# A hybrid decoder layer on one core: the last expert's gate and up products ahead of the last but one's down product

## The chip, the core and the metric

The kernel runs on one core of a Trainium2 chip. Five engines work side by side: TensorE (matmuls, PE in the profile, its weight loads PEld), VectorE (DVE), ScalarE (ACT), GpSimd (POOL) and SyncE (SP, which here issues nearly all transfers). They meet only in semaphores. The metric is the device time of one execution in microseconds, from runs that are not profiled; the profile is of one further execution.

## The reference

One step of a decoder layer for 512 prompt tokens and 32 sampled tokens, 544 rows of 1,024 floats, all in 32-bit floats. Mixing (gated spatial units and sparse attention) comes first and is not touched by the change. What matters here is the mixture of experts at the end:

```python
for e in range(N_EXPERTS):                                  # 16 experts
    h = jax.nn.silu(xt @ w_gate[e]) * (xt @ w_up[e])        # 1024 -> 512
    y = y + combine[:, e:e + 1] * (h @ w_down[e]).astype(jnp.float32)   # 512 -> 1024
...
y_prompt = _rms(xp, final_norm_g)
```

Each token goes to two experts of 16; `combine` holds their weights, zero for the others.

## The kernel before, in words

Each expert gets only the rows of its tokens. Experts are sorted by their number of tokens into places n = 0 to 15, and each place has a fixed capacity (`CAPS`, line 64): place 13 holds 96 rows ("middle"), places 14 and 15 hold 64 ("light"). If a capacity does not do, a flag leads to a slow branch at the end (`more != 0`), which the given inputs do not take.

The weights of an expert are three slabs of 2 MB (w_gate, w_up, w_down). SyncE issues their loads on one queue, in a fixed order (lines 618 to 679), each as soon as its buffer is free; each of the three has three buffers. At the end the order is: down 13, gate 14 and up 14 in their turns, then down 14 (four pieces), gate 15, up 15 (two halves), down 15 (four pieces). Behind them stand the loads of the 512 prompt rows for the final sum, issued once GpSimd's last scatter-add has landed, then the 32 sampled rows, which go to a buffer that the down weights of place 14 used and so wait until expert 14's down product has ended, then the stores of the output.

TensorE works one expert in these steps:
- `turn_of(n)` turns the gathered rows (line 1294); ScalarE and VectorE evict them.
- `first_of(n)` is gate and up (`light_gate_up`, line 1348): 16 pairs of matmuls, gate weights waited for at line 1357, up weights below it; for the last expert the first half of up is waited for on its own.
- ScalarE makes the silu (line 1971), VectorE multiplies it with up into `h_light` (`multiplied`, line 2723).
- `light_turned(n)` (line 1376) turns `h_light` on TensorE into a bank of its own; VectorE copies it to `hT_light` (`split_columns`, line 2739).
- `last_of(n)` is the down product (`light_down`, line 1385), four steps f of two matmuls each; ScalarE (line 1998) and VectorE (line 2765) evict its two halves, scaled (`y_out`).

The helper `mm` records all matmuls under line 705. TensorE's queue is in order: what stands behind a wait does not start. The order is written out by hand at lines 1536 to 1603. In the loop, `first_of(n)` comes ahead of `last_of(n - 1)`, so that the matmuls of a later expert lie beside the evictions of an earlier one; at its end stand

```python
            last_of(E - 2)
            first_of(E - 1)
            more = te.value_load(ints[0:1, 80:81], min_val=0, max_val=1)
```

and then, in both branches, `light_turned(E - 1)` and `last_of(E - 1)`. After that one-hot matmuls spread the rows of the last two experts over the tokens and add rows read back from memory (`own_rows`, `last_experts_spread`); VectorE and ScalarE do the final norm. ScalarE and VectorE have the order of their own work written out in `experts` (lines 2000 and 2782).

Of the kernel before, what the change touches and what calls it, by code (L numbers as in the profile page):

```python
# [25 lines left out]
P = 128  # L26
# [30 lines left out]
E, EH = 16, 512  # L57
# [3 lines left out]
LIGHT_CAP = 64  # L61
# [18 lines left out]
def is_tiny(n):  # L80

    return cap_of(n) == TINY_CAP
# [95 lines left out]
def hybrid_layer(nc, t, o):  # L178
# [5 lines left out]
    with ExitStack() as ctx:  # L184
# [122 lines left out]
        he = [qf[:, 512 * k:512 * (k + 1)].rearrange("p (f n) -> p f n", f=FE) for k in range(2)]  # L307
        sg = [qf[:, 1024 + 512 * k:1024 + 512 * (k + 1)].rearrange("p (f n) -> p f n", f=FE) for k in range(2)]
        hT_light = qf[:, 512:768]
        sg_light = qf[:, 1536:1792]  # L310
        h_light = qf[:, 1792:2048]
        hT_tiny, sg_tiny, h_tiny = qf[:, 512:640], qf[:, 1536:1664], qf[:, 1792:1920]
# [390 lines left out]
        def _(te):  # L703
            def mm(out, lhsT, rhs, start=True, stop=True):
                return nc.tensor.matmul(out, lhsT, rhs, start=start, stop=stop)  # L705
# [670 lines left out]
            def light_turned(n):  # L1376

                te.wait_ge(sem("hl_ready"), split_before(n) + 1)
                after(te, "y_out0", n - 1)
                after(te, "y_out1", n - 1)  # L1380
                for c in range(2):
                    ins = nc.tensor.transpose(pb[5 + 2 * (n % 2)][:, P * c:P * c + P], h_light[:, P * c:P * c + P], ident)
                ins.then_inc(sem("hl_turned"), 1)

            def light_down(n):

                te.wait_ge(sem("h_ready"), n + 1)
                if n < E - 1:
                    te.wait_ge(sem("wd_in%d" % (n % 3)), DOWN_LOADS[n % 3] * (n // 3 + 1))
                after(te, "y_out0", n - 1)  # L1390
                after(te, "y_out1", n - 1)
                wv = down_slots[n % 3]
                for f in range(FE):
                    if n == E - 1:
                        te.wait_ge(sem("wd_last%d" % f), 16)
                    q, c = divmod(f, 2)
                    for d in range(2):
                        ins = mm(pb[4 + 2 * (n % 2)][64 * d:64 * d + 64, :], hT_light[:, P * c + 64 * q:P * c + 64 * q + LIGHT_CAP],
                                 wv[f][:, W * d:W * d + W], f == 0, f == FE - 1)
                        if f == FE - 1:  # L1400
                            ins.then_inc(sem("y_mm"), 1)
# [123 lines left out]
            def last_of(n):  # L1525

                if is_tiny(n):
                    tiny_down(n)
                elif is_light(n):
                    light_down(n)  # L1530
                elif is_split(n):
                    middle_down(n)
                else:
                    down(n, n, n % 2, n // 2, cap_of(n), True)
# [11 lines left out]
            for n in range(2, E - 1):  # L1546
# [6 lines left out]
                    light_turned(n)  # L1553
                elif is_split(n):
                    middle_turned(n)
            last_of(E - 2)
            first_of(E - 1)
            more = te.value_load(ints[0:1, 80:81], min_val=0, max_val=1)

            def own_rows(i, n):  # L1560

# [32 lines left out]
                    last_expert_spread(i, n, own and i == 2)  # L1594

            with te.If(more == 0):
                light_turned(E - 1)
                last_of(E - 1)
                own_rows(2, 1)
                last_experts_spread(True)  # L1600
            with te.Else():
                light_turned(E - 1)
                last_of(E - 1)
                te.wait_ge(sem("y_out0"), E)
                te.wait_ge(sem("y_out1"), E)
                for b in range(1, PASSES):
                    for r in range(TILES):
                        tokens_in_slots(r, TILES * b)
                    weights_in_slots()
                te.wait_ge(sem("slots_ready"), 1 + 2 * PASSES)  # L1610
                with te.Fori(1, PASSES) as b:
                    expert_units(b, gate_up, te, down, rows_turned)

                te.wait_ge(sem("y_out0"), PASSES * E)
                te.wait_ge(sem("y_out1"), PASSES * E)
                last_experts_spread(False)
# [3 lines left out]
        def _(act):  # L1620
# [340 lines left out]
            def silu(n):  # L1961

                par = n % 2
                act.wait_ge(sem("g_mm"), n + 1)
                after(act, "h_ready", n - 1)
                cap = cap_of(n)
                if cap == TINY_CAP:
                    A(sg_tiny, pb[2][:, 0:128], ACT.Silu).then_inc(sem("silu"), 1)
                    return
                if cap == LIGHT_CAP:  # L1970
                    A(sg_light, pb[2][:, 0:256], ACT.Silu).then_inc(sem("silu"), 1)
                    return
                if cap == MIDDLE_CAP:
                    A(sg_middle, pb[2][:, 0:384], ACT.Silu).then_inc(sem("silu"), 1)
                    return
                A(sg[par][:, :, 0:cap], pb[2][:, :].rearrange("p (f n) -> p f n", f=FE)[:, :, 0:cap], ACT.Silu).then_inc(sem("silu"), 1)

            def y_out(n):
                act.wait_ge(sem("y_mm"), 2 * n + 1)
                if n not in (E - 2, E - 1):  # L1980
                    after(act, "y_added", 16 * adds_to(n - 1))
                cap = cap_of(n)
                par = n % 2
                if cap == TINY_CAP:
                    for d in range(2):
                        ins = A(ye[par][0:TINY_CAP, 256 * d:256 * d + 256], pb[4 + 2 * par][32 * d:32 * d + TINY_CAP, 0:256],
                                ACT.Copy, scale=slot_w_low[32 * d:32 * d + TINY_CAP, n:n + 1])
                    ins.then_inc(sem("y_out0"), 1)
                    return
                if cap == MIDDLE_CAP:  # L1990
                    A(ye[par][0:64, 0:512], pb[4 + 2 * par][0:64, :], ACT.Copy, scale=slot_w[0:64, n:n + 1])
                    act.wait_ge(sem("y_mm"), 2 * n + 2)
                    for d in range(2):
                        ins = A(ye[par][64:MIDDLE_CAP, 256 * d:256 * d + 256], pb[5 + 2 * par][32 * d:32 * d + MIDDLE_CAP - 64, 0:256],
                                ACT.Copy, scale=slot_w_rest[32 * d:32 * d + MIDDLE_CAP - 64, n:n + 1])
                    ins.then_inc(sem("y_out0"), 1)
                    return
                A(y_to(n)[:, 0:512], pb[4 + 2 * par][0:cap, :], ACT.Copy, scale=slot_w[0:cap, n:n + 1]).then_inc(sem("y_out0"), 1)

            def experts(b):  # L2000

                if b:
                    rows_out(E * b)
                for n in range(E * b, E * b + E - 1):
                    silu(n)
                    rows_out(n + 1)
                    if n == 1:
                        act.wait_ge(sem("slots_ready"), 3)
                    if n > E * b:
                        y_out(n - 1)  # L2010
                y_out(E * b + E - 2)
                silu(E * b + E - 1)

            experts(0)
            act.wait_ge(sem("flag_ready"), 1)
# [59 lines left out]
        def _(dve):  # L2075
# [656 lines left out]
            def split_columns(n):  # L2732

                dve.wait_ge(sem("hl_turned"), split_before(n) + 1)
                dve.wait_ge(sem("y_mm"), 2 * n if same_kind(n) else 2 * n - 2)
                if is_tiny(n):
                    ins = V.tensor_copy(hT_tiny, pb[5 + 2 * (n % 2)][:, 0:128])
                elif is_light(n):
                    ins = V.tensor_copy(hT_light, pb[5 + 2 * (n % 2)][:, 0:256])
                else:  # L2740
                    ins = V.tensor_copy(hT_middle, pb[5 + 2 * (n % 2)][:, 0:384])
                ins.then_inc(sem("h_ready"), 1)
# [39 lines left out]
            def experts(b):  # L2782

                if b:
                    rows_out(E * b)
                if b == 0:
                    placed_tables()
                    overflow_flag()
                for n in range(E * b, E * b + E - 1):
                    rows_out(n + 1)  # L2790
                    multiplied(n)
                    if n == 0:
                        placed_weights()
                        dve.wait_ge(sem("slots_ready"), 3)
                    if n > E * b:
                        y_out(n - 1)
                    if is_split(n):
                        split_columns(n)
                    if n == 1:
                        last_expert_rows()  # L2800
                y_out(E * b + E - 2)
                multiplied(E * b + E - 1)
                if b == 0:
                    split_columns(E - 1)

            experts(0)
            more = dve.value_load(ints[0:1, 80:81], min_val=0, max_val=1)
# [289 lines left out]
```

## Time and profile before

| | |
|---|---|
| runs, not profiled | 705.33, 705.59, 709.66 us; median 705.59 |
| profiled execution, span from first to last instruction | 710.8 us (its time beside that is not given) |
| TensorE busy | 666.5 us, 94% of the span |
| VectorE, ScalarE, GpSimd busy | 255.8, 200.0, 142.7 us |
| mean granted TensorE clock | 0.987 |
| DMA | 185.51 MB, mean 261 GB/s |
| chain that ended last, by line | TensorE line 705: 70%; transfers of w_down: 6%; SyncE line 483: 4% |

A busy TensorE says little by itself, as its share is an average over stages: in the last 110 us, the experts, the transfers move 320 GB/s, more than the mean. What bounds the end is read from the chain of waits, from the timeline of the stretch, from the time between the issue of a transfer and its landing, and from the granted clock. All times below are microseconds from the start of the span.

### The profile page before, as it was taken

The page shows a single profiled execution, that of the slowest core. Times are in us where ns is not written, and L with a number is a line of the kernel's source. Part 1 is how long each engine was busy: PE and PEld are TensorE (multiplying, and loading weights), DVE is VectorE, ACT ScalarE, POOL GpSimd, SP SyncE. Part 2 cuts the span into 40 slices and gives each one's busy share as a digit, 9 for nine tenths or more (in the row PEclk, how much of TensorE's full clock was granted, in tenths as well). Part 3 has the DMA queues.
Part 4 walks back from the last instruction along what each step waited for, and adds up shares of the span by engine and source line. Part 5 has one row for each costly group of instructions (what it writes and reads, how often), then busy time and mean ns, then how long its engine had stood idle before and what let it go on. Part 6 is the DMA issues. An engine that isn't in the chain of part 4 may idle for free.

```text
span 710.8 us, 14926 instructions
## 1 busy us (share of the span) xinstructions
PE 666.5 (94%) x5488; PEld 422.2 (59%) x5488; DVE 255.8 (36%) x817; ACT 200.0 (28%) x515; POOL 142.7 (20%) x226
## 2 busy tenths in 40 slices
PE   4999999999999788999999999999999999798795
PEld 2486497847746355557544557766685856365442
DVE  4148220136524765775233656102111111110216
ACT  4110212103122793476432532111112011111204
POOL 0405007130044086600000111012111112020000
PEclk9999999999999999999999999999999999999998
DMA  9996138063379276700498269999999999999973
GB/s 337 375 347 199 67 129 298 15 225 119 123 239 332 82 195 162 240 1 16 172 395 349 82 257 339 387 379 373 382 380 397 364 385 371 377 392 383 360 274 138
DMA packets 57145, 185.51 MB, mean 261 GB/s; under 512 B 9115, under 2 KB 31292, under 8 KB 50922
## 3 DMA queue, kind: packets, MB, share of 16 engines
q1 hardware_dynamic: 44938, 152.01, 56.8%
q0 software_dynamic: 11936, 32.35, 15.0%
q8 instruction: 45, 0.74, 0.4%
q14 instruction: 34, 0.28, 0.1%
q10 hardware_dynamic: 192, 0.13, 0.1%
HBM read 172.18 MB, written 14.45 MB: 263 GB/s over the span
## 4 chain that ended last, share of the span: by engine, by line
PE 77%; DMA 9%; SPq 6%; DVE 5%; ACT 2%; issue 2%; DVEq 0%; ACTq 0%
PE ps L705 70%; DMA ring<-in_w_down_dram 6%; SPq L483 4%; PE ps L954 2%; DMA ring<-in_cmp_pages_dram 1%; SPq L443 1%; PE ps L1294 1%; DMA ring<-in_w_in_dram 1%; PE ps L1138 1%; PE ps L801 1%; PE ps L981 1%; ACT tabs L1767 1%; PE ps L1058 0%; DVE vnr L2369 0%; DVE xr L2365 0%
## 5 line engine op out<-in xcount | busy, mean ns | idle before, releaser
L705 PE MATMUL ps<-ring,xr 128*128 128x512 f32 (+3 forms) x640 | 140.1, 416 | 9.6 <-DMA ring<-in_w_in_dram 9.6
L705 PEld LDWEIGHTS ps<-ring,xr 128*128 128x128 f32 (+1 forms) x640 | 68.9, 152 | 72.9 <-issue 59.9
L705 PE MATMUL ps<-ring,vnr 128*32 128x128 f32 (+1 forms) x1152 | 77.6, 322 | 1.1 <-DMA ring<-in_w_up_dram 0.7
L705 PE MATMUL ps<-ring,work 128*32 128x128 f32 (+2 forms) x512 | 71.9, 369 | 0.0
L443 POOL DMA_DIRECT2D ring<-in_sel_pages_dram x96 | 51.6, 538 | 92.0 <-issue 57.0
L705 PEld LDWEIGHTS ps<-ring,vnr 128*32 128x32 f32 (+1 forms) x1152 | 53.8, 122 | 25.1 <-issue 7.8
L705 PE MATMUL ps<-ring 128*128 128x128 f32 (+1 forms) x512 | 60.2, 279 | 1.9 <-DMA ring<-in_cmp_pages_dram 1.9
L3002 POOL DMA_INDIRECT x_rows<-kvn,qbd x14 | 20.6, 1471 | 200.7 <-DVE kvn L2759 61.2
L705 PEld LDWEIGHTS ps<-ring 128*128 128x128 f32 x512 | 59.1, 191 | 2.4 <-DMA ring<-in_cmp_pages_dram 2.1
L705 PE MATMUL ps<-ring,qT 128*32 128x256 f32 (+2 forms) x320 | 54.5, 501 | 6.0 <-DMA ring<-in_w_down_dram 5.5
L2687 DVE TENSOR_TENSOR vnr<-ps,vec 128x256 f32<-128x256 f32 (+3 forms) x15 | 7.7, 514 | 133.7 <-PE ps L1294 133.7
L443 POOL DMA_DIRECT2D ring<-in_cmp_pages_dram x64 | 34.8, 544 | 81.2 <-PE ps L705 54.4
L705 PEld LDWEIGHTS ps<-ring,work 128*32 128x32 f32 (+1 forms) x512 | 33.5, 130 | 25.5 <-issue 24.1
L1767 ACT ACTIVATE tabs<-tabs,rt 128x128 f32<-128x128 f32 (+3 forms) x64 | 35.2, 555 | 18.6 <-DVE rt L2222 18.5
L705 PEld LDWEIGHTS ps<-ring,qT 128*32 128x32 f32 (+2 forms) x320 | 20.2, 131 | 34.0 <-issue 30.3
L1958 ACT ACTIVATE vnr<-ps,vec 128x64 f32<-128x64 f32 (+3 forms) x60 | 15.0, 333 | 78.5 <-PE ps L1294 78.5
L2222 DVE CUSTOM_DVE_ANT_0 tabs<-ps,tabs 128x128 f32<-128x128 f32 (+3 forms) x64 | 28.1, 488 | 14.7 <-PE ps L705 13.9
L954 PEld LDWEIGHTS ps<-cst,tabs 128*128 128x128 f32 x160 | 17.6, 143 | 12.0 <-issue 7.2
L954 PE MATMUL ps<-cst,tabs 128*128 128x128 f32 x160 | 22.6, 284 | 1.8 <-ACT xr L1777 0.9
L705 PE MATMUL ps<-xr,kvn 128*64 128x128 f32 (+2 forms) x264 | 22.9, 310 | 0.3 <-DVE xr L2325 0.3
L705 PE MATMUL ps<-vnr,ring 128*128 128x128 f32 x192 | 21.8, 275 | 0.0
L705 PEld LDWEIGHTS ps<-vnr,ring 128*128 128x128 f32 x192 | 21.6, 192 | 0.0
(426 smaller groups left out, 823.1 us busy)
## 6 DMA issues: line engine op xcount, KB each, us to landing
ring<-in_w_gate_dram SPq DMA_DIRECT2D x11, 2048.0 KB, 26.2
ring<-in_w_down_dram SPq DMA_DIRECT2D x10, 2048.0 KB, 34.1
ring<-in_w_up_dram SPq DMA_DIRECT2D x9, 2048.0 KB, 29.7
xr<-in_w_gate_dram SPq DMA_DIRECT2D x5, 2048.0 KB, 33.3
tabs<-in_w_up_dram SPq DMA_DIRECT2D x5, 2048.0 KB
ring<-in_cmp_pages_dram SPq DMA_DIRECT2D x64, 128.0 KB, 5.3
ring<-in_cmp_pages_dram POOLq DMA_DIRECT2D x64, 128.0 KB, 5.4
ring<-in_w_in_dram SPq DMA_DIRECT2D x3, 2048.0 KB, 9.0
```

The source lines that it names most:

```text
L443: eng.dma_start(dst[:, 256 * j + part.start:256 * j + part.stop], table[bass.ds(page, 1), :, part].rearrange("o p n -> (o p) n")).then_inc ...
L483: sp.dma_start(dst, src).then_inc(sem(name), 16)
L705: return nc.tensor.matmul(out, lhsT, rhs, start=start, stop=stop)
L801: ins = nc.tensor.transpose(bank[:, 128 * m:128 * m + rows], src, ident[0:rows, 0:rows])
L954: ins = nc.tensor.transpose(pb[4 + g][:, at:at + P], prob[s % 3][:, g, n * k + P * m:n * k + P * m + P], ident)
L981: ins = nc.tensor.transpose(pb[7][:, P * h:P * h + P], oT[pair % 2][:, P * h:P * h + P], ident)
L1138: ins = nc.tensor.transpose(pb[2 + h][:, P * k:P * k + rows], x2[0:rows, i, W * h + P * k:W * h + P * k + P], ident[0:rows, 0:rows])
L1767: A(v, v, ACT.Exp, scale=-1.0, bias=rt[:, 160 + u % 32:161 + u % 32], accum_out=rt[:, total:total + 1]).then_inc(sem("probs"), 1)
L1958: ins = A(xeT[par][:, c, 0:cap], pb[0][:, P * c:P * c + cap], ACT.Copy, scale=g2c[:, c:c + 1])
L2222: return V.tensor_tensor_reduce(out, a, b, scale, 3.0e38, ALU.add, ALU.min, acc)
L2687: V.tensor_tensor(xeT[par][:, 4:8, 0:cap], pb[1][:, :].rearrange("p (k n) -> p k n", k=4)[:, :, 0:cap], g2c[:, 4:8][:, :, None].to_broadca ...
L3002: po.indirect_dma_start(scratch_x3, bass.IndirectOffsetOnAxis(slot_tokens[0:cap, n:n + 1].bitcast(U32), 0), ye[n % 2][0:cap, :], None, com ...
```

## The change

On TensorE, expert 15's gate and up come ahead of expert 14's down product. Expert 15's transposes are made between the second and third of the four steps of that down product, and no longer in the two branches. Since `hT_light` is still read by the second half of it, expert 15's turned rows go to other columns, `hT_light_last`. On ScalarE and VectorE the eviction of expert 14 comes after the silu, the product and the copy of expert 15. No load is issued at another place. The slow branch keeps its order for later passes (`if b`).

```diff
+        hT_light_last = qf[:, 0:256]
...
                 wv = down_slots[n % 3]
+                hT = hT_light_last if n == E - 1 else hT_light
                 for f in range(FE):
+                    if n == E - 2 and f == 2:
+                        light_turned(E - 1)
                     if n == E - 1:
                         te.wait_ge(sem("wd_last%d" % f), 16)
                     q, c = divmod(f, 2)
                     for d in range(2):
-                        ins = mm(pb[4 + 2 * (n % 2)][64 * d:64 * d + 64, :], hT_light[:, P * c + 64 * q:P * c + 64 * q + LIGHT_CAP],
+                        ins = mm(pb[4 + 2 * (n % 2)][64 * d:64 * d + 64, :], hT[:, P * c + 64 * q:P * c + 64 * q + LIGHT_CAP],
...
-            last_of(E - 2)
             first_of(E - 1)
             more = te.value_load(ints[0:1, 80:81], min_val=0, max_val=1)
+            last_of(E - 2)
...
             with te.If(more == 0):
-                light_turned(E - 1)
                 last_of(E - 1)
                 own_rows(2, 1)
                 last_experts_spread(True)
             with te.Else():
-                light_turned(E - 1)
                 last_of(E - 1)
...  (ScalarE, experts)
-                y_out(E * b + E - 2)
+                if b:
+                    y_out(E * b + E - 2)
                 silu(E * b + E - 1)
+                if b == 0:
+                    y_out(E - 2)
...  (VectorE, split_columns and experts)
-                dve.wait_ge(sem("y_mm"), 2 * n if same_kind(n) else 2 * n - 2)
-                if is_tiny(n):
+                dve.wait_ge(sem("y_mm"), 2 * n if same_kind(n) and n < E - 1 else 2 * n - 2)
+                if n == E - 1:
+                    ins = V.tensor_copy(hT_light_last, pb[5 + 2 * (n % 2)][:, 0:256])
+                elif is_tiny(n):
...
-                y_out(E * b + E - 2)
+                if b:
+                    y_out(E * b + E - 2)
                 multiplied(E * b + E - 1)
                 if b == 0:
                     split_columns(E - 1)
+                    y_out(E - 2)
```

## Rows read from the trace of the kernel before

**Rows 1.** The page's chain that ended last: shares of the span by engine.
```profile
PE 77%; DMA 9%; SPq 6%; DVE 5%; ACT 2%; issue 2%; DVEq 0%; ACTq 0%
```
**Rows 2.** The chain of waits from 560 us on: start us, us, what.
```profile
622.09 44.99 DMA ring<-in_w_down_dram
...
688.80 14.34 PE ps L705 x48
```
**Rows 3.** Waits of TensorE, 600 to 673 us: us in total, times, longest us.
```profile
PE ps L705 <- DMA ring<-in_w_down_dram: 5.5, 3, 2.7
```
**Rows 4.** Timeline, 655 to 711 us: start us, us, engine, line, instruction, [idle before, releaser].
```profile
667.22 5.52 PE L705 MATMUL ps<-ring,qT 128*64 128x512 f32 x48 [1.47 <-DMA ring<-in_w_down_dram]
...
672.66 0.44 PE L1382 MATMUL ps<-cst,qT 128*128 128x128 f32 x2
...
673.57 0.99 DVE L2759 TENSOR_SCALAR kvn<-ps,qbd 32x256 f32<-32x256 f32 x2
674.59 0.42 DVE L2739 COPY qT<-ps 128x256 f32<-128x256 f32 x1
...
675.07 2.97 PE L705 MATMUL ps<-work,qT 128*64 128x512 f32 x8 [1.97 <-DVE qT L2739]
...
680.25 7.08 PE L705 MATMUL ps<-ring,vnr 128*64 128x256 f32 x64
...
680.50 0.76 DVE L2765 TENSOR_SCALAR tabs<-ps,qbd 64x512 f32<-64x512 f32 x1 [5.48 <-PE ps L705]
...
687.38 0.42 DVE L2723 TENSOR_TENSOR qT<-qT,ps 128x256 f32<-128x256 f32 x1 [6.12 <-PE ps L705]
...
687.85 0.44 PE L1382 MATMUL ps<-cst,qT 128*128 128x128 f32 x2 [0.53 <-DVE qT L2723]
...
688.80 3.65 PE L705 MATMUL ps<-ring,qT 128*64 128x512 f32 x16 [0.52 <-DVE qT L2739]
```
**Rows 5.** Stretches: busy of PE, PEld, DVE, ACT, POOL; granted clock, DMA share, GB/s.
```profile
675.83:679.25 3.42, 3.42 (x10) 0.96 (x8) 0.00 (x0) 0.00 (x0) 0.95 (x1) 0.50 0.76 302
...
614.39:617.80 3.41, 3.41 (x11) 1.22 (x9) 0.00 (x0) 0.00 (x0) 0.00 (x0) 0.50 0.98 362
```
**Rows 6.** Timeline of TensorE, 600 to 623 us.
```profile
613.35 7.21 PE L705 MATMUL ps<-ring,qT 128*64 128x512 f32 x48 [2.70 <-DMA ring<-in_w_down_dram]
```
**Rows 7.** Issues: SyncE's timeline row, then the transfer's KB and us to landing.
```profile
638.84 1.04 SPq L483 DMA_DIRECT2D ring<-in_w_gate_dram  x1
ring<-in_w_gate_dram SPq DMA_DIRECT2D x1, 2048.0 KB, 39.1
...
652.36 4.07 SPq L483 DMA_DIRECT2D ring<-in_w_up_dram  x1
ring<-in_w_up_dram SPq DMA_DIRECT2D x1, 1024.0 KB, 32.3
...
666.72 0.93 SPq L483 DMA_DIRECT2D ring<-in_w_down_dram  x1
ring<-in_w_down_dram SPq DMA_DIRECT2D x1, 512.0 KB, 23.0
```
**Rows 8.** Line 1357, from 655 us: durations in ns, first and last start.
```profile
L1357 PEldq EVENT_SEMAPHORE  x2: 51/51/51, 656.5 to 678.0; - x2
```
**Rows 9.** Line 1558, the register load on TensorE's sequencer: durations in ns, start.
```profile
L1558 PEldq TENSOR_LOAD <-ints x1: 487/487/487, 685.0 to 685.0; - x1
```
**Rows 10.** The tail: timeline rows, and the first row load's us to landing.
```profile
684.15 0.34 SPq L483 DMA_DIRECT2D xr<-x_rows  x1
xr<-x_rows SPq DMA_DIRECT2D x1, 512.0 KB, 6.9
...
692.39 1.13 PE L705 MATMUL ps<-xr,cst 128*128 128x512 f32 x2
...
697.70 0.42 DVE L2820 TENSOR_TENSOR xr<-ps,xr 128x256 f32<-128x256 f32 x1
```

## The prediction

> **What bounds the kernel now.** I read the chain of waits first. Its shares name TensorE most of the time, but behind them stand 9% of DMA and 6% of SyncE's queue [rows 1]. In order of time the chain shows where those lie: one transfer of w_down, 44.99 us from its issue, carries the chain from 622.09 to 667.08 us; from 688.80 the chain is TensorE alone for 14.34 us, up to the final norms [rows 2]. So the experts before the last three are paced by weights that arrive, and the last down product and the final sums by matmuls. The waits of TensorE between 600 and 673 us say the same: 5.5 us on w_down in three waits [rows 3]. The change lies at the seam of the two.
>
> The timeline around the seam [rows 4] is what has to be followed. The reader is to see five things in it.
> 1. Expert 13's down product starts at 667.22 after a wait of 1.47 us for its weights, which landed at 667.08 [rows 2]; TensorE has no lead on the stream here.
> 2. The transposes of expert 14 end at 672.66 + 0.44 = 673.10. Then TensorE stands for 1.97 us, because VectorE still evicts expert 13 (line 2759, 0.99 us) and copies the turned rows of 14 behind that (line 2739, from 674.59).
> 3. Expert 14's down product takes from 675.07 to 680.25, 5.18 us, where expert 15's, of the same shape (16 records), takes 3.65 us.
> 4. Expert 15's gate and up take 7.08 us with no wait, to 687.33.
> 5. Two short waits follow, 0.53 us ahead of expert 15's transposes and 0.52 us ahead of its down product.
>
> The 5.18 us is clock. The granted clock is 0.50 (1.2 of 2.4 GHz) from 675.83 to 679.25 [rows 5], right after the stand of 1.97 us. The same is seen once before: a wait of 2.70 us ends at 613.35 [rows 6], and the clock is 0.50 from 614.39 to 617.80 [rows 5]. In both it is back at 1.00 between 4.2 and 4.45 us after the matmuls began again.
>
> **What the change could remove.** 1.97 us of standing, 5.18 - 3.65 = 1.53 us of slow clock, and 0.53 + 0.52 = 1.05 us of short waits: 4.55 us at most, 0.6% of the run.
>
> **What it asks for instead.** First in line after 673.10 is now expert 15's gate product. Its weights are the step on which all turns. SyncE issues them at 638.84 and they land 39.1 us later, at 677.94 [rows 7]. The sequencer of TensorE bears this out: its last semaphore event at line 1357 (the wait for gate weights) stands at 678.0 [rows 8]. In the kernel before, this wait costs nothing, because expert 14's down product, whose weights are ahead of those in the queue, keeps the array busy from 675.07 to 680.25. The change puts that cover behind the wait. No DMA issue moves, so the transfer lands when it did.
>
> Gate and up, step by step. Start: 677.94 + 0.14 (what passed between landing and first matmul at 667.08 and 667.22) = 678.08, a stand of 4.98 us in place of 1.97. The clock falls as before, since TensorE stops at the same 673.10. I take it to return about 4.3 us after the restart, between the two rows of it, so about 682.4; until then half the work is done, which loses 2.15 us. End: 678.08 + 7.08 + 2.15 = 687.3, the 687.33 of before. Bounds: if the clock is back at 679.25 as it was, only 0.6 us is lost, but then the second half of the up weights binds: issued at 652.36, landed 32.3 us later at 684.7 [rows 7], its 1.77 us of matmuls (a quarter of 7.08) end at 686.6, so 0.7 us earlier. If the slow stretch lasts twice the 3.41 us of the rows, to 682.66, the end is 687.45; if three times, it is 1.7 us later still.
>
> So expert 15's gate and up end where they ended, and expert 14's down product, which stood before them, comes after them. From there on, before: 0.53 + 0.44 + 0.52 + 3.65 = 5.1 us to the end of the last down product. After: 3.65 (down of 14, both halves, full clock) + 0.44 (transposes of 15) + 3.65 = 7.74 us. The difference is **+2.6 us**.
>
> The other edits:
> - The first half of 14's down product, 1.8 us, covers the product of gate and up on VectorE (0.42 us, line 2723 [rows 4]); its second half covers the copy into the new columns, 0.42 us by line 2739. Both short waits go. If the cover failed, they would come back: 0 to 1.05 us; I take 0.
> - Evicting expert 14 moves behind the silu on ScalarE and behind the copy on VectorE. It takes 0.76 us [rows 4] and lies beside the last down product's 3.65 us; who waits for it is the sum of rows 2, behind that product. 0. The register loads of both engines stand behind it and fit in the rest.
> - The register load on TensorE's sequencer, 487 ns, ran at 685.0, ahead of the array by 2.3 us [rows 9]. It still runs ahead, behind the same product: 0, at worst 0.5.
> - The last down weights land at 666.72 + 23.0 = 689.7 [rows 7], and are asked for from about 691.3 on: 0.
> - SyncE's load of the last 32 tokens waits for expert 14's down product, 680.25 before, about 691.4 now. Behind it in the queue stand the load of the norm's weights and the output stores, which begin much later. The sum that needs both stood at 697.70 [rows 10], about 700.3 now, so it has some 9 us; a load of rows took 6.9 us [rows 10] while weights were still moving. 0, upper bound 1 us.
> - The rows for the final sums land at 684.15 + 6.9 = 691.0 [rows 10], ahead of their first use both before (692.39 [rows 10]) and after: nothing is late in the tail, so it shifts whole.
>
> Sum: +2.6 us, from +1.9 to about +4.3 within this mechanism. The profiled execution's span is 710.8 us, which gives 713.4. The runs shown are shorter than that, 705.59 us median, so some waits in them must be shorter than in the trace; on that median the forecast is 708.2 us.
>
> One estimate stands apart. From 667.08 to 677.94, two slabs of 2,048 KB (4.19 MB) landed one after the other, expert 14's down and 15's gate: 386 GB/s. The Trainium skill, HBM Reference, Specifications, has a core that streams alone at about 425 GB/s. By that the gate weights would land 1.0 us earlier and the sum would be about +1.6 us, an estimate; the trace has the slower rate, with the scatter-adds among the transfers, and I keep to it.
>
> **Rivals.**
> - *The stream is ahead in the timed runs* (not slower). Two of the three shown are 5 us shorter than the traced span, and if the stretch before 667 is where they gain, TensorE may meet weights that are already there. For it: the time difference. Against: 5.5 us of waits for w_down alone would have to go before TensorE gains any lead, and a faster stream brings down 13 and gate 15 forward together; the 10.86 us between them against 5.9 us of matmuls is what makes the stand. The point from which it decides: gate 15 there 2.6 us sooner, relative to TensorE, gives 0. With no stand at all it is -4.55 at the array; but the first sum needs rows that land at 691.0 against 692.39 now, so -1.4 unless they come forward too: 704.2 us, at the very best 701.1.
> - *The clock returns early*, with the up weights as the next to be waited for: +1.9, 707.5 us.
> - *The clock stays low a stretch longer*, or the gate weights land later in the timed runs (slower): +4.3, 709.9 us. In all the rows the slow stretch ended before the fifth microsecond of matmuls, which speaks against.
> - *Nothing happens*: the new order could be undone by a wait shared with the old one. Nothing in the diff gates 15's gate product on 14's down; the order of the queue is the order of the code. 705.6 us.
>
> **How the numbers follow.** Forecast +2.6: 0.70. Early clock: 0.10. Stream ahead: 0.12. Longer slow clock or later weights: 0.06. Nothing: 0.02. Range: from the stream-ahead case, cut at -1.0, to the longer slow clock, +4.2: 704.6 to 709.8 us, which leaves out under 2 in 10. The bound that a measurement of this kernel can tell is about 1%, 7.06 us; one of three runs shown was 4 us above the others. No case reaches it: even the whole removable amount is 4.55 us. Faster by over 1%: 0.01, slower by over 1%: 0.03, within: 0.96.
>
> **What will show it.** Right: a stand of TensorE of about 5 us after the transposes of expert 14, ended by the transfer of w_gate; a granted clock of 0.5 in the first half of the gate product; gate and up end near where they did, counted from the landing of down 13; 14's down product in two halves with the transposes between, at full clock, with no waits of 0.5 us around them; the tail as long as before. Wrong: the gate product starting within 1 us of the transposes (then the time falls), a wait on w_up in place of w_gate, or a wait in the tail for the last tokens' rows.

## The result and the profile after

The changed kernel takes 710.62 us (median of 22 runs, 707.79 to 714.52). The kernel before, in 22 runs beside them, takes 708.28 us (705.33 to 712.65). The ratio is 1.0037, 95% interval 1.0021 to 1.0053: slower by 2.6 us, 1.5 to 3.8; the medians differ by 2.3 us. In a second comparison (e6_after_again, 12 runs against 23), for which +1.5 to +3.7 us had been expected, the ratio is 1.005 (1.0025 to 1.0075), 3.5 us, and the medians differ by 2.9. Both differences are clear of zero, and both are well under the 1% that the prediction took as the bound of a measurement. The difference is near the +2.6 us that was forecast, but 710.62 us lies above the range, 704.6 to 709.8, because the base was another.

The profiled execution of the changed kernel has a span of 710.9 us. Its timeline around the seam (start us, us, engine, line, instruction, [idle before, releaser]); it answers to [rows 4] and the first sum in [rows 10]:

```profile
664.30 5.52 PE L706 MATMUL ps<-ring,qT 128*64 128x512 f32 x48 [1.16 <-DMA ring<-in_w_down_dram]
...
669.75 0.44 PE L1383 MATMUL ps<-cst,qT 128*128 128x128 f32 x2
...
675.48 9.87 PE L706 MATMUL ps<-ring,vnr 128*64 128x256 f32 x64 [5.29 <-DMA ring<-in_w_gate_dram]
...
685.17 1.90 PE L706 MATMUL ps<-work,qT 128*64 128x512 f32 x8
...
687.00 0.44 PE L1383 MATMUL ps<-cst,qT 128*128 128x128 f32 x2
687.37 1.08 PE L706 MATMUL ps<-xr,qT 128*64 128x512 f32 x4
...
689.14 3.60 PE L706 MATMUL ps<-ring,qT 128*64 128x512 f32 x16
...
692.67 1.13 PE L706 MATMUL ps<-xr,cst 128*128 128x512 f32 x2
```

The same steps are there in the new order. The stand after expert 14's transposes is now 5.29 us and is ended by w_gate, not by VectorE. Gate and up take 9.87 us where [rows 4] has 7.08. Behind them nothing waits: the down product of 14 in two halves, the transposes of 15 between them, the last down product, the first sum.

The chain of waits of the same execution (start us, us, what) puts the transfer of gate 15 where [rows 2] had down 13:

```profile
635.80 39.54 DMA ring<-in_w_gate_dram
675.35 0.14 issue
675.48 11.59 PE ps L706 x72
```

The granted clock (stretch, busy of PE, PEld, DVE, ACT, POOL, clock, DMA share, GB/s); it answers to [rows 5]:

```profile
674.26:681.08 6.82, 5.60 (x27) 3.51 (x29) 0.00 (x0) 0.00 (x0) 0.00 (x0) 0.50 0.73 249
681.08:685.17 4.09, 4.09 (x40) 2.92 (x38) 0.00 (x0) 0.39 (x1) 0.00 (x0) 1.00 0.83 319
```

The slow stretch is 6.82 us, twice that of before, and it ends 5.6 us after the restart at 675.48.

The second half of up 15, SyncE's issue and us to landing, as in [rows 7]:

```profile
649.78 4.06 SPq L484 DMA_DIRECT2D ring<-in_w_up_dram  x1
ring<-in_w_up_dram SPq DMA_DIRECT2D x1, 1024.0 KB, 32.3
```

It lands at 682.1. The two spans must not be subtracted: in this execution the stream was some 2.6 us earlier than in the rows of before (682.1 against 684.7), and only by that do the last down products end at nearly one place, 692.7 and 692.45. Counted from that landing to the end of the last down product, before takes 692.45 - 684.7 = 7.8 us, after 692.74 - 682.1 = 10.6 us. That is the loss: 2.9 us in this pair of traces. Another pair, e6_after_again (693.89 - 683.4 = 10.5 us) and e9_before_again (7.5 us), gives 3.0.

### The profile page after: what moved, and what is told of

Its sections match the earlier page's. It is cut to its first block, busy times and chain, and to the rows that moved or that the text cites. A ratio compares the mean times of both kernels' runs of the same rounds, so it can differ in the third digit from the quotient of the medians.

```text
span 710.9 us, 14926 instructions
## 1 busy us (share of the span) xinstructions
PE 663.8 (93%) x5488; PEld 422.8 (59%) x5488; DVE 255.8 (36%) x817; ACT 200.0 (28%) x515; POOL 142.3 (20%) x226
## 4 chain that ended last, share of the span: by engine, by line
PE 76%; DMA 14%; DVE 5%; ACT 2%; issue 2%; SPq 2%; DVEq 0%; ACTq 0%
PE ps L706 69%; DMA ring<-in_w_gate_dram 12%; PE ps L955 2%; SPq L444 1%; DMA ring<-in_cmp_pages_dram 1%; PE ps L1295 1%; DMA ring<-in_w_in_dram 1%; PE ps L1139 1%; PE ps L802 1%; PE ps L982 1%; ACT tabs L1769 1%; PE ps L1059 0%; DVE vnr L2374 0%; DVE xr L2370 0%; PE ps L858 0%
## 5 line engine op out<-in xcount | busy, mean ns | idle before, releaser
L706 PE MATMUL ps<-ring,vnr 128*32 128x128 f32 (+1 forms) x1152 | 79.3, 327 | 8.0 <-DMA ring<-in_w_gate_dram 7.2
L706 PEld LDWEIGHTS ps<-ring,vnr 128*32 128x32 f32 (+1 forms) x1152 | 55.3, 124 | 31.8 <-issue 15.9
L706 PE MATMUL ps<-ring,qT 128*32 128x256 f32 (+2 forms) x320 | 52.7, 489 | 4.4 <-DMA ring<-in_w_down_dram 4.4
```

## The experiments

Two theories were to be told apart. Mine: the change loses because TensorE asks for gate 15 ahead of down 14, while the queue brings it behind. Against it: the change costs by itself (the moved evictions, the transposes in the middle), or the stream of weights sets the end whatever the order. Each kernel below was timed beside the kernel before, 12 runs or 6 of its own against 23 to 29 of before, unless it says otherwise.

**e1_queue_follows**: the changed kernel, the queue in the order of its use.

```diff
-                if n == E - 1:
-                    down_in_turn(n - 1)
...
-                if NEAR <= n < E - 1:
+                if n >= NEAR:
                     down_in_turn(n - 1)
```

> The changed kernel, with the loads in the order of its use: gate 15 and both halves of up 15 go on SyncE's queue ahead of down 14. Theory (order of use against order of the queue): gate 15 then lands about 5.4 us sooner, near the end of expert 14's transposes, so the stand of 5.3 us and the slow clock behind it go; the pieces of down 14 land later, the last near 683.4 on the scale of the trace before, and the last of down 15 where it did, 689.7, so the last down product ends near 690.7 against 692.45 and the kernel comes out 1 to 2 us under the kernel before, some 4 us under the changed one. Rival (the moved transposes or evictions cost the time): as the changed kernel, +2.6 us. Rival (the whole stream sets the end whatever the order): 0.

Measured: 711.68 us, ratio 1.0047 (1.0026 to 1.0068). The forecast gain did not come. Timeline of e1:

```profile
669.92 0.44 PE L1381 MATMUL ps<-cst,qT 128*128 128x128 f32 x2
670.61 7.13 PE L704 MATMUL ps<-ring,vnr 128*64 128x256 f32 x64 [0.25 <-DMA ring<-in_w_gate_dram]
...
682.41 3.19 PE L704 MATMUL ps<-work,qT 128*64 128x512 f32 x8 [4.68 <-issue]
```

The first half of the theory holds: the gate product waits 0.25 us, gate and up run at full clock in 7.13 us. But a stand of 4.68 us came back ahead of 14's down product. The profile names no releaser; by the code this product waits for all four pieces of its weights on one count, and the last piece was issued late:

```profile
649.95 4.07 SPq L484 DMA_DIRECT2D cst<-in_w_down_dram  x1
cst<-in_w_down_dram SPq DMA_DIRECT2D x1, 512.0 KB, 32.4
```

It lands at 682.3, and the product starts at 682.41. My expectation had let the pieces be used as they land.

**e5_pieces**: e1, and each of the four pieces waited for by itself, on counts that nothing uses any more by then.

```diff
+        NEAR_SEMS = ("g1_in", "cst_in", "alibi_in", "pages_in")
...
-                    load(down_slots[2][f], slab("w_down", placed[n])[:, D * f:D * f + D], "wd_in2")
+                    load(down_slots[2][f], slab("w_down", placed[n])[:, D * f:D * f + D],
+                         NEAR_SEMS[f] if n == E - 2 else "wd_in2")
...
-                if n < E - 1:
+                if n < E - 2:
...
+                    if n == E - 2:
+                        te.wait_ge(sem(NEAR_SEMS[f]), 32)
```

> As e1 (the changed kernel, gate 15 and up 15 ahead of down 14 on the queue), and each of the four pieces of down 14 is waited for by itself, as those of down 15 are. e1's trace shows why its expectation failed: gate 15 was there in time (0.25 us of waiting), but the down product of 14 waited 4.68 us for all four pieces, the last of which landed only 5.1 us ahead of the last weights of all. Theory (what is asked for in pieces can start in pieces): 14's down product starts within 0.5 us of gate and up, the last down product ends 0.9 to 1.3 us after the last weights land, against 2.69 in the traced run of before and 1.96 in e3, and the time comes out 0.5 to 1.8 us under before. Rival (the stream as a whole sets the time, PE's order is nothing): as before or as e1, 0 to +3 us.

Measured: 708.39 us, ratio 1.0002 (0.9978 to 1.0027). Timeline of e5:

```profile
671.21 7.13 PE L706 MATMUL ps<-ring,vnr 128*64 128x256 f32 x64 [0.24 <-DMA ring<-in_w_gate_dram]
678.14 1.06 PE L706 MATMUL ps<-work,qT 128*64 128x512 f32 x4
679.50 1.08 PE L706 MATMUL ps<-work,qT 128*64 128x512 f32 x4 [0.30 <-DMA work<-in_w_down_dram]
680.51 0.44 PE L1383 MATMUL ps<-cst,qT 128*128 128x128 f32 x2
681.68 1.08 PE L706 MATMUL ps<-xr,qT 128*64 128x512 f32 x4 [0.74 <-DMA xr<-in_w_down_dram]
...
688.07 1.08 PE L706 MATMUL ps<-ring,qT 128*64 128x512 f32 x4 [0.20 <-DMA ring<-in_w_down_dram]
...
689.29 0.30 PEld L706 LDWEIGHTS ps<-xr,cst 128*128 128x128 f32 x2 [1.02 <-DMA xr<-x_rows]
```

The long stand is gone; what is left are waits of 0.74 us and less, each ended by the next piece. Some 3 us of the loss of e1 and of the changed kernel (1.005 beside it) came back: the loss lay in the order of the queue and the size of what is waited for, and what else the change may cost is within the interval of this run against before, -1.6 to +1.9 us. The expected 0.5 to 1.8 us under before can't be seen in the times. In the trace the other half of the expectation came: the last down product ends at 689.15, 1.1 us after the last down weights landed (688.0), against 2.7 us in the rows of before. Right behind it the weight load of the first sum is released by its rows, the next transfer, so little more can be gained there. The rival of this run, that the stream as a whole sets the time, is therefore not excluded by it; that TensorE's order is nothing is excluded by the change itself, and by the next run.

**e4_queue_alone**: the kernel before with e1's edit of the queue, TensorE untouched.

> The kernel before with the loads in the other order alone: gate 15 and up 15 ahead of down 14, TensorE's order untouched. Theory (each order needs its own queue): down 14's last piece lands near 683.4, TensorE stands ahead of it from 673 to about 680 with the slow clock behind, and gate and up of 15 come after: 3.5 to 6 us slower than before. Rival (the order of the queue does not matter): 0.

Measured: 720.7 us, ratio 1.0189 (1.0156 to 1.0222): 13.4 us, by the medians 12.2, over twice what was expected. Timeline of e4, and the clock (columns as above):

```profile
681.51 3.68 PE L703 MATMUL ps<-work,qT 128*64 128x512 f32 x8 [12.06 <-issue]
```

```profile
671.74:685.39 13.65, 3.88 (x10) 1.38 (x12) 0.00 (x0) 0.00 (x0) 1.39 (x1) 0.50 0.80 294
```

The stand is 12.06 us, to the last piece, and the slow clock holds for 13.65 us. I had put the end of the wait where single pieces would have let it be. From the end of expert 14's transposes to the end of the last down product this trace takes 29.6 us, 10.3 more than e9 below; its own time, 719.05 us, was one of the three shorter of six. The rival (the order does not matter) falls.

**e2_filled**: the changed kernel with matmuls that nothing reads in the stand.

```diff
+            def keep_busy(n):
+                te.wait_ge(sem("xt_ready"), 2 * E)
+                for _ in range(n):
+                    mm(pb[0][:, 0:384], ident, cst[:, 0:384])
...
+            keep_busy(8)
             first_of(E - 1)
```

> The changed kernel with 8 matmuls of 384 columns into an unused bank ahead of expert 15's gate product, 5.1 us of them at full clock, so that TensorE does not stand while the gate weights come. Theory (the stand and the slow clock behind it each cost): the clock stays at 1.00, gate and up take 7.1 us in place of 9.87, the wait for the weights itself stays, and the time falls by 2 to 2.8 us from the changed kernel, to about that of before (-0.3 to +0.6 us). Rival (only the stand counts, the clock is hidden by the wait for up): +2.6 us as the changed kernel.

Measured: 710.88 us, ratio 1.0043 (1.002 to 1.0067): no gain over the changed kernel (1.0037 and 1.005) that can be seen, where 2 to 2.8 us had been expected. Timeline of e2:

```profile
671.99 5.33 PE L706 MATMUL ps<-cst 128*128 128x384 f32 x16
677.24 5.40 PE L706 MATMUL ps<-ring,vnr 128*64 128x256 f32 x48
683.80 1.95 PE L706 MATMUL ps<-ring,vnr 128*64 128x256 f32 x16 [1.16 <-DMA ring<-in_w_up_dram]
```

The clock stays at 1.00 and the gate product runs at full speed, into a wait of 1.16 us for the second half of up. From the landing of that half (683.75) to the end of the last down product (693.13) this trace takes 9.4 us, against 10.6 after. So of the 2.8 us by which the slow clock lengthened gate and up, some 1.3 lay behind the landing and the rest beside the transfer, as the rival had it. A gain of 1.3 us is one that 12 runs can't tell.

**e3_before_filled**: the kernel before with `keep_busy(3)` ahead of `last_of(E - 2)`.

> The kernel before with 3 matmuls of 384 columns into an unused bank, 1.9 us, in TensorE's stand of 1.97 us ahead of expert 14's down product. Theory: the clock stays at 1.00, that down product takes 3.65 us in place of 5.18, and the time falls by 1.0 to 1.5 us, as the rows for the first sum land 1.4 us ahead of their use. Rival (the rows of the tail or the last down weights bind): the wait moves behind the last down product and the time stays within 0.3 us.

Measured: 709.36 us, ratio 1.0017 (0.9997 to 1.0037): no gain. Timeline of e3:

```profile
670.08 2.10 PE L705 MATMUL ps<-cst 128*128 128x384 f32 x6
672.21 1.94 PE L705 MATMUL ps<-work,qT 128*64 128x512 f32 x8
673.97 1.03 PE L705 MATMUL ps<-xr,qT 128*64 128x512 f32 x4
674.83 1.03 PE L705 MATMUL ps<-cst,qT 128*64 128x512 f32 x4
675.69 5.35 PE L705 MATMUL ps<-ring,vnr 128*64 128x256 f32 x48
682.20 1.95 PE L705 MATMUL ps<-ring,vnr 128*64 128x256 f32 x16 [1.16 <-DMA ring<-in_w_up_dram]
```

The down product of 14 is short, from 672.21 to 675.69, and the same wait of 1.16 us for up takes over. In the kernel before, too, the 1.97 us and the slow clock cost little: from the end of expert 14's transposes to the end of the last down product e3 takes 19.0 us, the rows of before 19.35. My expectation fell, and the wait that came is one that its rival had not named: up, not the last down weights.

**e7_before_light** and **e8_after_light**: both kernels with half of each gate slab of places 3 to 15 not loaded.

```diff
+                if n > FIXED:
+                    load(gate_slots[n % 3][:, 0:SLOT // 2], slab("w_gate", e)[:, 0:SLOT // 2], "wg_in%d" % (n % 3))
+                    return
                 load(gate_slots[n % 3], slab("w_gate", e), "wg_in%d" % (n % 3))
```

> The kernel before with half of each gate slab of places 3 to 15 not loaded (13 MB less; the matmuls run on what an earlier expert left there). All else is the same. Theory (the scatter of the runs and the waits before the seam come from the weight stream): most of the 8.4 us of waits for weights between 600 and 667 us goes, so 5 to 9 us less than before, and the runs gather, with a standard deviation under 0.9 us against 1.9. Rival (the scatter comes from the attention part or the clock): the deviation stays near 1.9 us.

> The changed kernel with the same halves left out, to be compared with e7. Theory (the change loses only because gate 15 is not there): with the weights there in time the stand goes and the change does what it removes, 2.5 to 4.5 us less than e7. Rival (the order itself costs, by the moved evictions, the transposes in the middle or the later load of the last tokens): 1 to 3 us more than e7.

Measured: e7 698.21 us (0.9863, 0.9839 to 0.9887), e8 693.08 us (0.9801, 0.9767 to 0.9834). With weights that lead, the changed order is faster by 5.1 us by the medians, 4.4 us by the ratios (0.0062 of 708.6 us), at the upper end of the 2.5 to 4.5 expected or past it. e7 itself is 9.7 us under before by the ratio, where 5 to 9 had been expected. Timelines around the seam, e7 and then e8:

```profile
658.09 0.44 PE L1385 MATMUL ps<-cst,qT 128*128 128x128 f32 x2
660.49 1.94 PE L708 MATMUL ps<-work,qT 128*64 128x512 f32 x8 [1.96 <-DVE qT L2742]
...
671.57 0.44 PE L1385 MATMUL ps<-cst,qT 128*128 128x128 f32 x2 [0.52 <-DVE qT L2726]
672.53 3.65 PE L708 MATMUL ps<-ring,qT 128*64 128x512 f32 x16 [0.52 <-DVE qT L2742]
```

```profile
656.85 0.44 PE L1386 MATMUL ps<-cst,qT 128*128 128x128 f32 x2
657.22 7.13 PE L709 MATMUL ps<-ring,vnr 128*64 128x256 f32 x64
664.17 1.89 PE L709 MATMUL ps<-work,qT 128*64 128x512 f32 x8
...
668.13 3.60 PE L709 MATMUL ps<-ring,qT 128*64 128x512 f32 x16
```

In e7 the three waits for VectorE of [rows 4] are there, and no other at the seam; in e8 none is. From the end of expert 14's transposes to the end of the last down product e7 takes 676.18 - 658.53 = 17.65 us, e8 671.73 - 657.29 = 14.44 us: 3.2 us. The spans of these two executions differ by 5.2 us; 1.2 of it lie ahead of the seam, where the two kernels are the same, and 0.7 behind it, and what makes these is open. The rival, that the order costs by itself, falls. On the scatter of the runs the test says little: the standard deviation is 1.0 us in e7 and 2.3 us in e8 (one run at 698.11), against 1.96 us for before; what makes the runs differ is not shown by it.

**e10_light_outside**: e8 with `light_turned(E - 1)` behind the whole down product of 14; one profiled execution.

> As e8 (the changed kernel with half of each gate slab of places 3 to 15 not loaded), but expert 15's transposes behind the whole of 14's down product and not within it: the new order of the products alone. Theory (the two parts of the change add up): from the end of expert 14's transposes to the end of the last down product 14.44 us become about 15.0, by one wait of 0.52 us for the copy, as the other (for the product of gate and up) is covered by the down product either way; so of the 3.2 us between e7 and e8 2.6 are the order's. Rival (the transposes in the middle are what saves): about 15.5 us or more.

Timeline of e10:

```profile
658.44 0.44 PE L1386 MATMUL ps<-cst,qT 128*128 128x128 f32 x2
...
669.30 0.44 PE L1386 MATMUL ps<-cst,qT 128*128 128x128 f32 x2
670.26 3.65 PE L709 MATMUL ps<-ring,qT 128*64 128x512 f32 x16 [0.52 <-DVE qT L2745]
```

From 658.88 to 673.91, 15.0 us, with the one wait of 0.52 us, as expected. So in these single executions the order of the products gives 2.6 of the 3.2 us and the place of the transposes 0.6.

**e9_before_again**: the kernel before, one further profiled execution.

> The kernel before once more, for another profiled execution of it. The one that the prediction rests on has a span of 710.8 us, and all timed runs lie 1.6 to 1.8 us above their span, so it answers to a run of 712.5 us, the top of the runs of before (704.9 to 712.5). Theory (the seam looks as in the rows in most executions, and the runs differ ahead of it): the stand of 1.97 us is there again and the last down product ends 1.9 to 2.8 us after the last weights land, while the span is 1 to 6 us shorter. Rival (fast runs have the weights there at the seam): no wait for the down weights of 13, and gate 15 lands before its product could start.

The span is 707.6 us, the time 709.26. Timeline of e9:

```profile
664.02 5.52 PE L705 MATMUL ps<-ring,qT 128*64 128x512 f32 x48 [1.16 <-DMA ring<-in_w_down_dram]
...
671.88 2.92 PE L705 MATMUL ps<-work,qT 128*64 128x512 f32 x8 [1.97 <-DVE qT L2739]
```

The seam is that of [rows 4], the wait for down 13 included; the clock is at 0.50 there again, from 672.70. Its second half of up lands at 681.8 and the last down product ends 7.5 us later, against 7.8 in the rows. From the end of expert 14's transposes to the end of the last down product it takes 19.36 us, the rows 19.35. A run 3 us shorter has the same seam, and the 3 us lie far ahead of it. In the execution of the rows TensorE waits 1.92 us for a load at 124 us, in e9 0.36; and its clock is at 0.50 from 204.79 to 208.21, where e9's stays at 1.00, so that the 16 matmuls there take 8.75 us in place of 7.13. The slow stretch of [rows 5] at 614.39 costs another 1.7 us, which e9 does not pay, but the waits for weights behind it have taken that up by 651 us. The rival, that shorter runs have the weights there, finds nothing in this execution; no run near 705 us was traced.

## Why the prediction was right or wrong

- **The base: wrong, and the step that failed.** The predicted time is a sum of 705.59 us, the median of three runs, and +2.6. In 22 runs the median of before is 708.28 us, in 29 and 23 others 708.46 and 708.60: the base was 2.7 us too low. Two of the three runs happened to come from the low end, 705.3 to 705.9 us. 708.28 + 2.6 is 710.9; measured is 710.62. The prediction explained the low base by waits that must be shorter in the timed runs than in the trace, whose span was 710.8 us. At the seam e9 does not bear that out: its span is 3.2 us shorter, and it stands there as the rows do. And a span is not a time: all timed runs lie 1.6 to 1.8 us above their span, so the rows were those of a run of about 712.5 us, the top of the runs of before, and 705.3 was near their bottom. The prediction did not say how a span stands to a time, and although it saw one run of 709.66 it did not carry into its range that the middle of the runs could lie between.
- **The stand ahead of the gate product: right.** 4.98 us forecast, 5.29 and, in another execution, 5.30 measured, ended by w_gate both times.
- **The slow clock: its length missed, its weight too.** Forecast to end about 4.3 us after the restart and to cost 2.15 us; it ended after 5.6 us and gate and up took 9.87 - 7.08 = 2.8 us more. The stretch was twice as long as in the rows, which the prediction had as a bound, but it also began later, 4.1 us after TensorE stopped and not 2.7 as in the rows, so it reached 5.6 us into the matmuls where that bound had 4.6. But e2 shows that the cost is not a term of its own: without the slow clock, the wait for up 15 takes 1.16 us of it.
- **Gate and up end where they ended: right but for the clock.** The prediction gave as reason that a stand and a slow clock replace another stand and slow clock. The runs show a firmer one: the second half of up 15. From its landing to the end of gate and up pass 2.64 us in the rows of before, 2.32 in e9, 2.0 in e3 and e2, where TensorE does wait for it, and 3.25 after. Its matmuls alone are 1.95 us. So in both orders gate and up end only 0.4 to 1.3 us later than this transfer allows, and what stands ahead of its landing can cost no more than that.
- **+2.6 us: right in size, by two misses that partly cancel.** What counts is what stands behind that point: 5.12 us before, 692.74 - 685.35 = 7.4 us after (7.74 forecast; the products overlap a little at their seams), which is +2.3; the clock's longer stretch adds 0.6 to 0.9 us in the traces, where the prediction had both orders end at one place. That makes 2.9 to 3.2 us; that the first comparison gives 2.6 is in part luck, the second gives 3.5. Both short waits went, as forecast.
- **The tail: right.** From the first sum to the end of the span 18.4 us before and 18.2 us after; the load of the last tokens was not waited for.
- **The rivals.** "The stream is ahead" is not what the runs did, but it is the case that e7 and e8 made by hand: at the array it gives 3.2 us where the prediction had 4.55 at most. The difference is mostly the clock: in e7 it stays at 1.00 at the seam, so there the 1.53 us of slow clock could not be removed.

The rate that set the stand: between the first matmul of down 13 (664.30) and that of gate 15 (675.48) two slabs came in, 4.19 MB in 11.2 us, 375 GB/s. The Trainium skill, HBM Reference, Specifications, has about 425 GB/s for a core that streams alone; the trace, with GpSimd's scatter-adds beside the stream, does not reach it, and the measurement decides. The Trainium skill, DMA: Bandwidth & Descriptors, Queues, rings and completion order, says that each DMA engine consumes the descriptors of a ring in the ring's order. The traces agree: with gate 15 issued ahead of down 14, its product could start at 670.61 in e1, against 675.48 behind it, on nearly the same stream.

## What to carry to other kernels

When weights arrive on one queue just in time, the order of the matmuls should follow the order of the queue (against it, TensorE's order alone cost 2.6 us here and the queue's alone some 13), and the size of a wait (four pieces on one count, or each by itself) is part of that: e1 and e5 differ by nothing else. Find the last transfer that the end hangs on, and count only what stands behind its landing; here stands and slow clock ahead of it cost 1.3 us at most, and filling them gave nothing that the timed runs could tell. Before a forecast of a time takes a median of three as its base, put the span of the profiled execution, and what lies around it, beside the spread of the runs.

## What the runs showed of the hardware that was not expected

How long the clock stayed at 0.50 did not follow from the stand alone: 3.4 us with a stand of 1.97 us in the rows of before and in e9, with 2.70 [rows 6] and with 4.68 (e1, from 682.96); 6.8 us with 5.29; 13.65 us around one of 12.06; and in e7, after a stand of 1.96 us, it did not fall at the seam at all. In the execution of the rows it also fell at 204.79 for 3.4 us, with TensorE busy in all of the 14 us before; in e9, in the same place of the program, it did not.

The transfer that the end hangs on comes in at a low rate. In the kernel before the transfers moved 147 to 217 GB/s in the stretches from 680 to 686 us, where the second half of up 15 lands (684.7), and 408 to 420 GB/s from 686 to 690. A scatter-add that GpSimd issued at 675.35 landed 8.7 us later, in the same stretch; whether it is the cause no run shows.

And one kernel on one core spread over 704.9 to 712.65 us in 74 runs without two separate groups, with a seam that looks the same in executions 3 us apart.
